# Values first in the projection stage of a two-layer trunk, with another order in the opening, the router and the last norm

### What does this kernel compute?

```python
def reference(x, ...):                 # x: (1, 256, 1024)
    for l in range(2):
        if l < 1:
            mix = short_conv_mixer(x, a_w_in[l], a_conv[l], a_w_out[l])    # D -> 3 D, 3 taps, D -> D
        else:
            kv_blocks = shared_kv(x, kv_w)                                 # D -> 3 groups x (512 keys + 512 values)
            mix = dilated_mixer(x, b_w_q[0], b_w_o[0], kv_blocks)          # D -> 3 x 512 queries; 512 -> D
        x = layer_norm(ALPHA * x + mix, ln_g[l, 0], ln_b[l, 0])
        ff = swiglu(x, ...) if l % 2 == 0 else moe_swiglu(x, ...)          # d_ff 2816; 8 experts of 3584, top 2
        x = layer_norm(ALPHA * x + ff, ln_g[l, 1], ln_b[l, 1])
    return x

def layer_norm(x, g, b):
    mu = jnp.mean(x, axis=-1, keepdims=True)
    var = jnp.mean(jnp.square(x - mu), axis=-1, keepdims=True)
    return (x - mu) * lax.rsqrt(var + 1e-5) * g + b
```

### Which lines change?

In the first group of the projection stage the values come first, by token tile, from two `as_deep` pieces; keys and queries follow, in banks 6 and 2. The first convolution piece multiplies its high weights with both channel parts before it waits for the low weights, and the convolution's loop is written out on TensorE. In the first norm a low-channel operation moves behind the normalising, and the second half of the transposes moves into the first product. The router's filling matmuls are spread. In the last norm the sum comes out of the addition, the variance from ScalarE's squares, and the last expert piece and the combination go by output half.

```diff
@@ SyncE
-            with sp.Fori(0, NG) as g:
+            for q in range(2):
+                load(qkv_w, q, as_deep, deep(kv_w, q * (KD // 2), AW))
+            for q in range(2):
+                load(qkv_w, 2 + q, as_cols, cols(kv_w, q * QI))
+            for q in range(2):
+                load(qkv_w, 4 + q, as_cols, cols(b_w_q[0], q * QI))
+            with sp.Fori(1, NG) as g:
@@ TensorE, chan_cols, the piece after a norm
                     if stage is not None and q == 0:
+                        turn_half(stage - 1, 1, 0)
                         pe.matmul(ps[:, bank, :], zero[:, 0:P], zero[:], start=True, stop=False)
...
+                                            if (i, k) == (0, 0):
+                                                turn_half(stage - 1, 1, 1)
@@ TensorE, the opening
-            with pe.Fori(0, NCA) as i:
+            def first_piece():
+                keep_warm(7)
+                pe.wait_ge(high_ok, 1)
+                hi, lo = as_cols(wh[:, 0, :]), as_cols(wl[:, 0, :])
+                pe.matmul(ps[:, 0, :], zero[:, 0:P], zero[:], start=True, stop=False)
+                for low in range(2):
+                    if low:
+                        pe.wait_ge(low_ok, 1)
+                    for i in range(QI // P):
+                        o = ps[:, 0, i * SEQ:(i + 1) * SEQ]
+                        c = slice(i * P, (i + 1) * P)
+                        for k in range(KD):
+                            if low:
+                                last = pe.matmul(o, lo[:, k, c], chh[:, k, :], start=False, stop=(k == KD - 1 and i == 1))
+                            else:
+                                pe.matmul(o, hi[:, k, c], chh[:, k, :], start=False, stop=False)
+                                pe.matmul(o, hi[:, k, c], chl[:, k, :], start=False, stop=False)
+                last.then_inc(pieces, 1)
+
+            for i in range(NCA):
...
+                    if (i, part) == (0, 0):
+                        first_piece()
+                        chan_cols(bank, conv_w, (0, 1), 0, skip=1)
@@ TensorE, after both norms: only the filling stays, and none after the second
                 keep_warm(WARM[2])
-                turn_normalised(n, 1)
-                keep_warm(WARM[3])
...
-            after_norm(1)
@@ TensorE, projection
+            def first_values():
+                o = [ps[:, t, :] for t in range(TT)]
+                c = [slice(t * P, (t + 1) * P) for t in range(TT)]
+                hi, lo = (as_deep(w) for w in piece(qkv_w, 0, 0))
+                for t in range(TT):
+                    if t:
+                        keep_warm(10)
+                        turn_half(1, 1, 0)
+                    pe.wait_ge(ch_high, HALF * TT * 2 + HALF * t + 1)
+                    for k in range(KD // 2):
+                        pe.matmul(o[t], chh[:, k, c[t]], hi[:, k, :], start=(k == 0), stop=False)
+                        pe.matmul(o[t], chh[:, k, c[t]], lo[:, k, :], start=False, stop=False)
+                        if (t, k) == (1, 0):
+                            turn_half(1, 1, 1)
+                    pe.wait_ge(ch_low, HALF * TT * 2 + t + 1)
+                    for k in range(KD // 2):
+                        last = pe.matmul(o[t], chl[:, k, c[t]], hi[:, k, :], start=False, stop=False)
+                last.then_inc(pieces, 1)
...
+            first_values()
+            chan_cols(6, qkv_w, (2, 3), 0)
+            chan_cols(2, qkv_w, (4, 5), 0)
@@ TensorE, router
-                if t:
-                    keep_warm(6)
+                if t == 0:
+                    keep_warm(3)
+                else:
+                    keep_warm(4)
...
+                    if t == 0 and k % 2:
+                        keep_warm(1)
@@ TensorE, end: the last piece by output half, and the combination too
+                        if final and c == NC - 1 and q == 1:
+                            for h in range(HALF):
...
+                                last.then_inc(y_ps if h == 0 else pieces, 1)
...
+                    for h in range(HALF):
+                        if h:
+                            keep_warm(2)
+                        pe.wait_ge(ye_ok, (2 if late else 0) + h + 1)
+                        combine(h)
@@ ScalarE: the second piece of the projection is rounded between the two tiles of the second norm
-                round_piece(phase, k)
+                    if (n, t) == (1, 0):
+                        round_piece(phase, k)
+                if n != 1:
+                    round_piece(phase, k)
@@ ScalarE, end
+                act.wait_ge(mean_ok, t + 1)
+                act.activation(rows_out, res[:, t, :], ACT.Square, bias=mv[:, t, 0:1], accum_out=mv[:, t, 1:2]).then_inc(var_ok, 1)
@@ VectorE, residual
-                            if n < 2:
-                                low_channels(n + 1, 0, 0)
-                            else:
+                            if n == 1:
+                                low_channels(2, 0, 0)
+                            if n == 2:
                                 router_channels(0)
...
+                    if n == 0:
+                        low_channels(1, 0, 0)
@@ VectorE, end
-                return dve.tensor_tensor(res[:, t, :], banks(6 * (1 - t), 2), res[:, t, :], ALU.add).then_inc(comb_ok, 1)
+                dve.tensor_tensor_reduce(out=res[:, t, :], in0=banks(6 * (1 - t), 2), in1=res[:, t, :], scale=1.0, scalar=0.0,
+                                         op0=ALU.add, op1=ALU.add, accum_out=mv[:, t, 3:4]).then_inc(comb_ok, 1)
...
+                summed(0)
+                scaled_deviation(0)
+                summed(1)
+                finished(0)
+                scaled_deviation(1)
+                finished(1)
```

More of the change, by code:

```diff
@@ L112, in hybrid_trunk @@
         num = sb("num", [P, 3])
-        spare = sb("spare", [P, 3])
+        spare = sb("spare", [P, 4])
         sidx = sb("sidx", [P, 1], I32)
@@ L233, in hybrid_trunk @@
         fin_ok, stored = sem("fin_ok"), sem("stored")
+        y_ps, mean_ok = sem("y_ps"), sem("mean_ok")
         block = ctx.enter_context(nc.Block())
@@ L489, in turn_stream, with chan_cols @@
                 last.then_inc(xT_ps, 1)
-            def chan_cols(bank, phase, places, rnd=0, stage=None):
+            def chan_cols(bank, phase, places, rnd=0, stage=None, skip=0):
                 for q, n in enumerate(places):
+                    if q < skip:
+                        continue
                     hi, lo = (as_cols(w) for w in piece(phase, n, rnd))
                     if stage is not None and q == 0:
+                        turn_half(stage - 1, 1, 0)
                         pe.matmul(ps[:, bank, :], zero[:, 0:P], zero[:], start=True, stop=False)
@@ L585, in _ @@
                         pe.wait_ge(mixT_ok, i + 1)
-                    chan_cols(bank, conv_w, (2 * part, 2 * part + 1), i)
+                    if (i, part) == (0, 0):
+                        first_piece()
+                        chan_cols(bank, conv_w, (0, 1), 0, skip=1)
+                    else:
+                        chan_cols(bank, conv_w, (2 * part, 2 * part + 1), i)
                 pe.wait_ge(gate_sb, i * 2 + 1)
@@ L620, in _, with keys_queries @@
             last_rows(1, dense_z, (5, 6), hidT, False, first=2)
-            after_norm(1)
-            def keys_queries(g, stage=None):
-                chan_cols(0, qkv_w, (0, 1), g, stage)
+            def keys_queries(g):
+                chan_cols(0, qkv_w, (0, 1), g)
+                pe.wait_ge(kq_ok, g * 2)
                 chan_cols(2, qkv_w, (2, 3), g)
@@ L637, in values @@
                 last.then_inc(pieces, 1)
-            for g in range(NG - 1):
-                keys_queries(g, 2 if g == 0 else None)
+            def first_values():
[16 more added lines that the diff above has]
+                last.then_inc(pieces, 1)
+                pe.wait_ge(high_ok, qkv_w.done(2, 0))
+                hi, lo = (as_deep(w[:, qkv_w.split(1), :]) for w in (wh, wl))
+                pe.wait_ge(ch_high, HALF * TT * 3)
+                for t in range(TT):
+                    for k in range(KD // 2, KD):
+                        pe.matmul(o[t], chh[:, k, c[t]], hi[:, k - KD // 2, :], start=False, stop=False)
+                for t in range(TT):
+                    pe.wait_ge(ch_low, HALF * TT * 2 + TT + t + 1)
+                    for k in range(KD // 2, KD):
+                        pe.matmul(o[t], chl[:, k, c[t]], hi[:, k - KD // 2, :], start=False, stop=False)
+                pe.wait_ge(low_ok, qkv_w.done(2, 0))
+                for t in range(TT):
+                    for k in range(KD // 2, KD):
+                        last = pe.matmul(o[t], chh[:, k, c[t]], lo[:, k - KD // 2, :], start=False, stop=(k == KD - 1))
+                last.then_inc(pieces, 1)
+            first_values()
+            chan_cols(6, qkv_w, (2, 3), 0)
+            chan_cols(2, qkv_w, (4, 5), 0)
+            pe.wait_ge(v_ok, 2)
+            for g in range(1, NG - 1):
+                keys_queries(g)
```

(72 more changed lines are left out.)

### What does the profiler show before the change?

The page is one execution under the profiler, slowest core; times in us unless marked ns, Lnnn a source line. Parts: engine busy times, 40 slices in busy tenths (PEclk is TensorE's granted clock), DMA queues, the critical chain, the costliest instruction groups (busy, mean ns, idle before and its releaser), DMA issues.

```text
span 1452.8 us, 18398 instructions
## 1 busy us (share of the span) xinstructions
PE 1417.9 (98%) x7672; PEld 1207.5 (83%) x7672; DVE 1138.1 (78%) x895; ACT 902.2 (62%) x632; POOL 30.4 (2%) x36
## 2 busy tenths in 40 slices
PE   8999999999999999999999999999999999999995
PEld 7988999989977788888888888888888888888884
DVE  3676545474468888888898888889889898888887
ACT  4334333333354677777777777777777777777773
POOL 1000000000000010000000000000000000000000
PEclk9999999999999999999999999999999999999998
DMA  9755555545532799999999999999999999999990
GB/s 332 263 175 174 174 182 194 176 161 185 176 115 105 275 351 398 382 393 388 378 377 386 372 367 394 381 355 395 386 353 396 386 374 373 394 374 370 395 392 35
DMA packets 209939, 444.25 MB, mean 306 GB/s; under 512 B 7068, under 2 KB 54580, under 8 KB 209828
## 3 DMA queue, kind: packets, MB, share of 16 engines
q1 hardware_dynamic: 205668, 427.01, 81.1%
q0 software_dynamic: 4192, 16.16, 3.8%
HBM read 436.32 MB, written 7.86 MB: 306 GB/s over the span
## 4 chain that ended last, share of the span: by engine, by line
PE 93%; DVE 5%; issue 1%; DMA 1%; ACT 0%; DVEq 0%; SPq 0%; ACTq 0%
PE ps L481 29%; PE ps L483 29%; PE ps L482 29%; PE ps L800 2%; PE ps L662 1%; PE ps L671 1%; PE ps L686 1%; DVE stats L1086 1%; DMA raw<-in_a_w_in_dram 1%; DVE tok L1103 1%; DVE tok L1098 0%; PE ps L760 0%; PE ps L475 0%; DVE res L1121 0%; DVE wl L1068 0%
## 5 line engine op out<-in xcount | busy, mean ns | idle before, releaser
L1068 DVE TENSOR_TENSOR wl<-raw,wh 128x2048 fp32r<-128x2048 f32 x357 | 816.4, 2290 | 255.4 <-ACT wh L878 254.9
L878 ACT CAST wh<-raw 128x2048 fp32r<-128x2048 f32 x357 | 682.0, 1914 | 338.1 <-PE ps L483 327.1
L481 PE MATMUL ps<-wh,parts 128*128 128x512 f32 x1476 | 582.7, 395 | 2.7 <-DVE parts L1253 1.3
L483 PE MATMUL ps<-wh,parts 128*128 128x512 f32 x1476 | 575.6, 390 | 0.0
L482 PE MATMUL ps<-wl,parts 128*128 128x512 f32 x1476 | 574.8, 389 | 0.0
L481 PEld LDWEIGHTS ps<-wh,parts 128*128 128x128 f32 x1476 | 277.2, 188 | 61.8 <-DVE wl L1068 3.7
L483 PEld LDWEIGHTS ps<-wh,parts 128*128 128x128 f32 x1476 | 277.0, 188 | 59.1
L482 PEld LDWEIGHTS ps<-wl,parts 128*128 128x128 f32 x1476 | 277.4, 188 | 55.4
L481 PE MATMUL ps<-chh,wh 128*128 128x256 f32 x704 | 200.7, 285 | 4.8 <-DVE wl L1068 4.4
L482 PE MATMUL ps<-chl,wh 128*128 128x256 f32 x704 | 200.1, 284 | 0.0
L483 PE MATMUL ps<-chh,wl 128*128 128x256 f32 x704 | 200.1, 284 | 0.0
(11 more groups left out here) (184 smaller groups left out, 552.8 us busy)
## 6 DMA issues: line engine op xcount, KB each, us to landing
raw<-in_moe_w_gate_dram SPq DMA_DIRECT2D x104, 1024.0 KB, 8.5
raw<-in_moe_w_up_dram SPq DMA_DIRECT2D x96, 1024.0 KB, 8.6
raw<-in_moe_w_down_dram SPq DMA_DIRECT2D x88, 1024.0 KB, 8.3
arena<-in_moe_w_down_dram SPq DMA_DIRECT2D x24, 1024.0 KB, 8.4
arena<-in_moe_w_up_dram SPq DMA_DIRECT2D x16, 1024.0 KB, 8.2
raw<-in_a_w_in_dram SPq DMA_DIRECT2D x12, 1024.0 KB, 12.5
raw<-in_kv_w_dram SPq DMA_DIRECT2D x12, 1024.0 KB, 5.1
raw<-in_ffn_w_gate_dram SPq DMA_DIRECT2D x11, 1024.0 KB, 5.3
```

Source lines behind the costliest of these rows:

```text
L481: pe.matmul(out, sh, mh, start=start, stop=False)
L483: return pe.matmul(out, sl, mh, start=False, stop=stop)
L878: act.copy(wh[:, phase.split(k), :], phase.raw(k)).then_inc(high_ok, 1)
L1068: dve.tensor_tensor(wl[:, s, :], phase.raw(k), wh[:, s, :].bitcast(F32), ALU.subtract).then_inc(low_ok, 1)
```

### How long did it take before?

| what | value |
|---|---|
| median of 3 runs | 1454.95 us |
| the profiled execution's own time, and its span | 1454.44 us, 1452.8 us |
| mean granted TensorE clock | 0.993 |
| busy: TensorE / VectorE / ScalarE | 1417.9 / 1138.1 / 902.2 us |
| VectorE L1068, remainder of one piece | 2.29 us |
| first norm: low channels ahead of the last residual (L1075) | 111.43 us, 0.67 us long |
| first norm: transposes of tile 1, first and second half | 115.55 and 117.00 us |
| first norm: first matmul of the next stage (L511) | 117.74 us |
| second norm: transposes of tile 1, first half (L488) | 310.60 us |
| router: 6 `keep_warm` matmuls, then transposes of tile 1 | 466.07 us for 2.09 us, then 467.95 us |
| last norm: last scaling on VectorE (L1377) | 1448.76 us for 1.42 us |

### Faster or slower?

Faster: a run takes 0.87% less time than it did.

The changed kernel takes 1442.26 us (median of 4 runs, 1442.05 to 1442.62) against 1454.88 us before (4 runs, 1454.79 to 1454.97). That is 12.6 us less, a ratio of 0.9913 with a 95% interval of 0.9898 to 0.9928. The profiled execution took 1442.22 us, its span is 1440.3 us, and the mean granted clock of TensorE is 0.998.

A forecast was written before the change was run, and what follows sets the result against it. TensorE was taken to bound the kernel, so gains come where it waits: opening 4.2, first norm 1.4, second norm 2.4, router 0.6, end 3.9, together 12.5 us. Forecast 1442.4 us, range 1439.6 to 1446.4.

The forecast's parts named there:

- TensorE is fed through the experts: Whole kernel: TensorE bounds it, busy 1417.9 of 1452.8 us, and the long expert stage keeps it fed.
- The opening gains 4.2 us: First weight piece: high part first, work starts at 12.4 us, 48 matmuls end at 18.1; gain 4.2 us after some loss.
- seven filling matmuls: Opening: they cover the idle time, so the higher clock is expected at once, 48 matmuls at 0.119 us.
- The first norm gains 1.4 us: First norm: one 0.67 us VectorE operation leaves the chain, matmuls start one half-turn earlier; gain 1.4 us.
- The second norm gains 2.4 us: Second norm: twelve first-value matmuls, 2.7 us, go where TensorE only fills and turns; 0.4 us of transposes inside; gain 2.4 us.
- The router gains 0.6 us: Router: filling matmuls no longer run slowly ahead of the transposes; gain 0.6 us.
- The end gains 3.9 us: After the last matmul: split of the final piece 1.2 us, statistics moved off VectorE about 2.7 us; gain 3.9 us.
- one rounding and one remainder: End: splitting the final piece by half hides one rounding and one remainder, 1.2 us.
- The statistics: End: statistics of both tiles, 2 x 1.29 us and small followers, leave VectorE for ScalarE; saves about 2.7 us.
- has room: End: ScalarE has room to take the statistics of both tiles from VectorE, saving about 2.7 us.

### Why was the prediction right, and which of its steps were not?

The forecast was 1442.4 us, and the time is 1442.26 us. The cause is that TensorE, busy for 98% of the span both before and after, lost time only at a few joints, and the change shortens those: the opening by 4.2 us, the first norm by 1.0, the second norm by 2.5, the router by 0.8, and the chain behind the last matmul by 1.0 and 2.8. These are read as the growing lead between the same points of the two traces, and they make 12.3 of 12.6 us. Three of them were confirmed by putting them back one at a time: the old opening alone costs 3.35 us (1445.61 us), the old order of keys before values costs 2.2 us (1444.45 us), and the old last norm costs 3.0 us (1445.22 us). The first norm, the router and the split of the last piece were read from the traces only; no run puts them back.

- **TensorE is fed through the experts, so early gains last: right.** The lead is 8.65 us where the first expert's rows are gathered and 8.59 us at the last weight matmul, 958 us later.
- **The opening gains 4.2 us: the size is right, one reason is wrong.** The forecast had the first weight matmul move from 14.76 to 12.4 us, and the rest come from a clock that seven filling matmuls would hold up. It moved to 12.60 us, and the piece ran at 0.12 us per matmul. But without the filling the kernel took 1442.22 us, the same: with the high weights first the wait is only 1.62 us, and the clock did not fall after it. So at this place the shorter wait was enough, and the filling was not the reason. The share of the clock lies between 1.3 and 2.0 us: 1.3 us is the difference between the old order with its wait filled (1444.27 us) and not filled (1445.61 us). The 2.0 us come from the kernel before, where the wait was 0.5 us longer (4.45 against 3.93 us) and the second piece started at 22.72 instead of 22.10 us.
- **The first norm gains 1.4 us: too high by 0.4.** One 0.67 us operation did leave VectorE's chain, and the first product did start 1.4 us earlier, measured from the last transposes of tile 0 (5.40 instead of 6.78 us after them). But the second half's transposes now stand inside that product. The second half of the product starts 8.80 instead of 9.84 us after the same point, so 1.0 us is left. The forecast subtracted such transposes at the second norm and forgot them at the first.
- **The second norm gains 2.4 us because twelve value matmuls replace filling: right.** They run from 300.97 to 303.8 us, in the place of twelve filling matmuls. The forecast read the stretch as filling and transposes only; TensorE also stood idle there for 1.48 and 0.79 us, of which 0.68 us is left. The start of the second tile hardly moved (0.2 us), because the ten filling matmuls ended after the tile was ready, by 0.74 us. With six of them the kernel took 1441.43 us, 0.8 us less.
- **The router gains 0.6 us: 0.8 measured.** The filling before the transposes takes 1.24 us for five matmuls after the change and took 2.09 us for six before. VectorE ends its last scaling of the second tile 5.99 us after the transposes of the first in both traces, but the transposes that wait for it started 0.66 us later before and start 0.06 us later now. The granted clock from 466.0 to 468.2 us was 0.67 before; from 458.0 to 460.5 us it is 1.00 now.
- **The end gains 3.9 us: 3.8 measured.** The split brought 1.0 us and not 1.2, and not by what the forecast named, one rounding and one remainder. The second rounding was already hidden behind the first remainder: from the last weight matmul to the first remainder that waits for it, it is 1.15 us before and after. What went is one remainder, 0.66 us, and 0.33 us between the start of the combination and the first addition (1.30 us before, 0.97 us now). The statistics brought 2.8 us, against 2.7. That ScalarE "has room" was barely true for the first tile. Between its squares and its square root stands a load of ScalarE's function table of 1.28 us, the root ends at 1433.35 us, and VectorE's reciprocal starts at 1433.38 us, 0.14 us after VectorE's last small operation had ended. The Trainium skill, in "ScalarE: Activation LUTs", section "What ACT_TABLE_LOAD costs", gives about 1283 ns for the load and about 1380 ns more for a drain at every switch to another set of functions. The trace agrees on the load with 1.28 us and shows no such drain here: from the end of the accumulator's reading at 1431.75 us to the root at 1433.05 us it is 1.30 us.

So the total of 12.5 us is right within 0.1 us partly by luck, as errors of opposite sign cancel: 0.4 us too much at the first norm and 0.1 at the end, against 0.2 us too little at the router, 0.1 at the second norm, and 0.3 us of the measured gain that no point of the table shows.

### What carries over to other kernels?

When one engine is busy nearly all the time, look for its joints, and fill them with real work that needs only what is ready: the high parts of the weights before their low parts, one token tile, one half of the output. Count what the move puts inside the new path as carefully as what it takes out. Size filling matmuls by when the awaited data arrive: seven in an opening wait of 1.62 us brought nothing, filling a wait of 3.93 us there brought 1.3 us (1444.27 against 1445.61 us), and ten at the second norm cost 0.8 us against six.

### What did the runs show of the hardware that was not expected?

- TensorE's clock did not answer at once to a wait. After 3.93 us of idle time in the opening the first eight matmuls still ran close to 0.12 us apart, and the next stood 0.21 us apart (granted clock 0.51), until 19.2 us; after 4.45 us the engine came back already slow.
- The length of the last wait alone does not tell whether the clock falls. A wait of 1.62 us in the opening left it at 1.00, and so did waits of 1.48 and 0.79 us at the second norm of the kernel before. Yet waits of 1.58 and 0.46 us at the same norm, with the keys before the values, were followed by the lower clock (0.21 us apart, granted clock 0.58 from 307.9 to 311.5 us) in the one execution that has a trace. In the router stage of the kernel before, 0.69 us of wait and sixteen small matmuls were followed by a granted clock of 0.67. What sets them apart was not tested. The Trainium skill, in "TensorE: Matmul & The Clock Gate", section "What's actually happening", says that the number of slow matmuls at the start of one kernel differs from run to run. No run here shows that for a wait inside a kernel; the four times with the keys first, 1444.16 to 1445.72 us, would fit it, but only one of them was traced.
- On VectorE, an addition over 1024 elements that also gives the row sum took 1.22 us, the same as the addition without it, plus 0.08 us to read the sum.
